# Residual and last scatter of a mixture of experts summed in the accumulator, layer 1 begun tile by tile, eight buffers for cached memory

### Which function is being tuned?

```python
for l in range(DEPTH):                                   # DEPTH = 2, D_MODEL = 1024
    mix = ...                                            # l = 0: HGRN2 and short conv; l = 1: GLA (q, k, v, g from x @ w_in_c)
    x = layer_norm(DN_ALPHA * x + mix, ln_g[l, 0], ln_b[l, 0])
    x = layer_norm(DN_ALPHA * x + memory_attention(x, mem_k[l], mem_v[l], w_mq[l], w_mo[l]), ln_g[l, 1], ln_b[l, 1])
    x = layer_norm(DN_ALPHA * x + hier_moe(x, ...), ln_g[l, 2], ln_b[l, 2])

def memory_attention(x, mem_k, mem_v, w_mq, w_mo):       # 4 heads of 256
    q = (x @ w_mq).reshape(bsz, T, MEM_HEADS, MEM_HD)
    p = softmax(einsum('bthd,bmhd->bhtm', q, mem_k) * MEM_HD ** -0.5)
    return einsum('bhtm,bmhd->bthd', p, mem_v).reshape(bsz, T, -1) @ w_mo

# hier_moe: each token goes to the best of 4 groups and there to the best 2 of 8 SwiGLU experts (1024 -> 512 -> 1024)
```

### What does the change do?

- `ACC` starts as ALPHA * X (GpSimd, after the second norm) instead of zero. For the last gang TensorE sums, for each tile, `ACC` by an identity and the scatter of `Y` into two PSUM banks; VectorE's norm reads these banks, without a step for the residual. This norm goes through the tiles in the order 0, 1, sample.
- Layer 1 begins with v: each tile is transposed and multiplied with v's weights as its norm ends; then q, k, g, g1. The 18 filling matmuls ahead of it are gone, and the order of the dense weights is q, v, k, g, g1, v1.
- Keys and values have eight places; the two new ones are in `MEMB`. All eight sample scores come before the prompt's second tile, and the sample's softmax before the prompt's second.
- The results are stored from SyncE's queue instead of GpSimd's.

```diff
-         {"q": 0, "k": 512, "g": 2048, "g1": 2560, "v": 1024, "v1": 1536})
+         {"q": 0, "v": 1024, "k": 512, "g": 2048, "g1": 2560, "v1": 1536})
...
+    def tile_order(inst):
+
+        return ORDER if inst % 3 else list(range(TT))
+
+    FINAL = (2, 0, 4)
...
-    HOMES = 6
+    HOMES, FRESH = 8, 6
...
-        KV = [r.take(2 * D) for _ in range(HOMES)]
+        KV = [*[r.take(2 * D) for _ in range(FRESH)], MEMB[:, 0, 0:2 * D], MEMB[:, 0, 2 * D:]]
...
@@ SyncE
-                    elif i == HOMES:
+                    elif i == FRESH:
                         while n < end:
                             used(n - SLOTS)
                             load_dense(n)
                             n += 1
-                    if HOMES <= i < HOMES + DB:
+                        sp.wait_ge(S("pipe_full"), number(("fill", l)))
+                        sp.wait_ge(S("memk_out"), 16 * (l + 1))
+                    if i >= HOMES:
                         sp.wait_ge(S("ssc"), count_at("ssc", l, i - HOMES + 1))
-                    elif i >= HOMES + DB:
-                        sp.wait_ge(S("pv_done"), count_at("pv_done", l, i - HOMES - DB + 1))
                     sp.dma_start(KV[i % HOMES], I["memory"][l, i]).then_inc(S(f"kv_in{i % HOMES}"), 16)
...
+            for n, t in enumerate(tile_order(LNS)):
+                sp.wait_ge(S("ln_done"), 3 * (LNS - 1) + n + 1)
+                dst = O["y_prompt"][0, t * P:(t + 1) * P, :] if t < PT_ else O["y_sample"].rearrange("b t d -> (b t) d")
+                sp.dma_start(dst, X[0:ROWS[t], t, :]).then_inc(S("y_out"), 16)
+            sp.wait_ge(S("y_out"), 16 * TT)
...
@@ GpSimd
-                pool.memset(ACC, 0.0)
                 pool.memset(PWT, 0.0)
                 st.tell(pool.memset(Y, 0.0), S("zeros"))
...
+                for n, t in enumerate(ORDER):
+                    pool.wait_ge(S("ln_done"), 3 * (1 + 3 * l) + n + 1)
+                    st.tell(pool.tensor_scalar(ACC[0:ROWS[t], t, :], X[0:ROWS[t], t, :], ALPHA, None, ALU.mult), S("acc_base"))
...
@@ TensorE, attention
-                for b in range(HOMES):
+                for b in range(DB):
                     sample_scores(b)
                 prompt_scores(1)
                 prompt_turn(0)
-                for b in range(HOMES, DB):
-                    sample_scores(b)
-                prompt_values(0)
-                prompt_turn(1)
                 pe.wait_ge(S("sp_ready"), count_at("sp_ready", l, 1))
                 for i in range(MT_):
                     last = tr(ps[:, 5, i * P:(i + 1) * P], SS[:, i * P:(i + 1) * P], ident)
                 last.then_inc(S("spt_ps"), 1)
+                prompt_values(0)
+                prompt_turn(1)
...
@@ TensorE, MoE, behind the loop
-                pe.wait_ge(S(f"y_sb{l}"), rm1 * GANGS + (GANGS + 1))
-                pe.wait_ge(S(f"pwt_sb{l}"), rm1 * GANGS + (GANGS + 1))
-                scatter(rm1 * GANGS + GANGS, range(SCATTERS))
-                pe.wait_ge(S(f"acc{l}"), rm1 * (GANGS * SCATTERS) + (GANGS + 1) * SCATTERS)
+                def final(t, j):
+
+                    return ps[0:ROWS[t], FINAL[t] + j, :]
+
+                pe.wait_ge(S(f"acc{l}"), rm1 * (GANGS * SCATTERS) + GANGS * SCATTERS)
+                for t in range(TT):
+                    if t == 1:
+                        pe.wait_ge(S(f"xg_a{l}"), rm1 * GANGS + (GANGS + 1))
+                        pe.wait_ge(S(f"xg_d{l}"), rm1 * GANGS + (GANGS + 1))
+                    for j in range(2):
+                        mm(final(t, j), ident[0:ROWS[t], 0:ROWS[t]], ACC[0:ROWS[t], t, j * HALF:(j + 1) * HALF], start=True, stop=False)
+                    if t == 0:
+                        pe.wait_ge(S(f"y_sb{l}"), rm1 * GANGS + (GANGS + 1))
+                        pe.wait_ge(S(f"pwt_sb{l}"), rm1 * GANGS + (GANGS + 1))
+                    for j in range(2):
+                        last = mm(final(t, j), PWT[:, cols(t)], Y[:, j * HALF:(j + 1) * HALF], start=False, stop=True)
+                    last.then_inc(S("final"), 1)
...
@@ TensorE, layers
-                run_jobs(("in", l))
                 if l == 0:
+                    run_jobs(("in", l))
                     pe.wait_ge(S("const_in"), 16)
+                else:
+                    for t in range(TT):
+                        xt = jobs["xt", 3 * l][2 * t:2 * t + 2]
+                        run_jobs(("xt", 3 * l), xt)
+                        pe.wait_ge(S("pipe_free"), xt[-1][0] + 1)
+                        run_jobs(("in", l), jobs["in", l][t:t + 1])
+                    run_jobs(("in", l), part(("in", l), after="v"))
...
-                if l + 1 < DEPTH:
-                    for _ in range(18):
-                        mm(ps[:, 2, 0:NT], ones[:], carry[:], start=True, stop=True)
-                    run_jobs(("xt", 3 + 3 * l))
...
@@ ScalarE, attention
                 prompt_exp(0)
+                act.wait_ge(S("smax"), count_at("smax", l, 1))
+                st.tell(fn(SS, ps[:, 4, 0:MEM], ACT.Exp, bias=small[:, 0, 0:1], accum_out=small[:, 1, 0:1]), S("sexp"))
                 prompt_turned(0)
                 prompt_exp(1)
-                act.wait_ge(S("smax"), count_at("smax", l, 1))
-                st.tell(fn(SS, ps[:, 4, 0:MEM], ACT.Exp, bias=small[:, 0, 0:1], accum_out=small[:, 1, 0:1]), S("sexp"))
...
@@ VectorE, norm
-                for n, t in enumerate(ORDER):
+                for n, t in enumerate(tile_order(inst)):
                     R = ROWS[t]
                     x = X[0:R, t, :]
-                    if src is not None:
-                        step(stt(x, x, ALPHA, src[0:R, t, :], ALU.mult, ALU.add))
+                    total = x
+                    if inst % 3 == 0:
+                        dve.wait_ge(S("final"), count_at("final", (inst - 1) // 3, n + 1))
+                        total = ps[0:R, FINAL[t]:FINAL[t] + 2, :].rearrange("p a n -> p (a n)")
...
-                        ins = dve.bn_stats(stat[0:R, j, :], x[:, j * HALF:(j + 1) * HALF])
+                        ins = dve.bn_stats(stat[0:R, j, :], total[:, j * HALF:(j + 1) * HALF])
...
-                    step(stt(x, x, mv[0:R, 0:1], GB[0:R, 0, :], ALU.subtract, ALU.mult))
+                    step(stt(x, total, mv[0:R, 0:1], GB[0:R, 0, :], ALU.subtract, ALU.mult))
...
@@ VectorE, attention
                 prompt_max(0)
                 prompt_norm(0)
-                prompt_max(1)
                 dve.wait_ge(S("ssc"), count_at("ssc", l, DB))
...
-                prompt_norm(1)
                 dve.wait_ge(S("sexp"), count_at("sexp", l, 1))
                 step(dve.reciprocal(small[:, 1, 1:2], small[:, 1, 0:1]))
                 tell(ts(SS, SS, small[:, 1, 1:2], None, ALU.mult), S("sp_ready"))
+                prompt_max(1)
+                prompt_norm(1)
...
@@ VectorE, MoE
                 dve.wait_ge(S("zeros"), l + 1)
+                dve.wait_ge(S("acc_base"), count_at("acc_base", l, TT))
...
-                for n in range(SCATTERS):
-                    dve.wait_ge(S(f"scat{l}"), rm1 * (GANGS * SCATTERS) + (GANGS * SCATTERS + n + 1))
-                    add_scattered(n)
-                dve.wait_ge(S(f"acc{l}"), rm1 * (GANGS * SCATTERS) + (GANGS + 1) * SCATTERS)
```

More of the change, by code:

```diff
@@ L288, in plan_xt @@
         def plan_xt(inst):
-            plan(("xt", inst), *[("xt", t, h) for t in (ORDER if inst % 3 == 2 else (0, PT_, 1)) for h in range(2)])
+            plan(("xt", inst), *[("xt", t, h) for t in ORDER for h in range(2)])
         for l in range(DEPTH):
-            for name, _ in in_cols[l]:
+            for name in (("f", "q", "g", "v", "bg", "cg", "h"), ("v", "q", "k", "g", "g1", "v1"))[l]:
                 stage = ("fill" if name in ("bg", "cg", "h", "v1") else "in", l)
-                if name[0] != "v":
+                if l and name == "v":
+                    for t in range(TT):
+                        plan(("xt", 3 * l), *[("xt", t, h) for h in range(2)])
+                        plan(stage, ("tok", name, t))
+                elif name[0] != "v":
                     plan(stage, *[("feat", name, c) for c in range(4)])
@@ L309, in build @@
             plan_xt(2 + 3 * l)
-            if l + 1 < DEPTH:
-                plan_xt(3 + 3 * l)
         def number(stage, name=None):
@@ L356, in build @@
             pmax=PT_, pexp=PT_, pr_ready=PT_, prt_ps=PT_, prt_sb=PT_, po_ps=PT_, oa_ready=TT, pv_done=DB,
-            memk_out=16, logits=TT, assigned=1, ranks=1, counts=1, rounds_known=1, gdiff=1, gexp=1)
+            memk_out=16, logits=TT, final=TT, acc_base=TT, assigned=1, ranks=1, counts=1, rounds_known=1, gdiff=1, gexp=1)
         def count_at(name, l, n):
@@ L558, in _ @@
                 pool.wait_ge(S("oa_ready"), count_at("oa_ready", l, TT))
-                pool.memset(ACC, 0.0)
                 pool.memset(PWT, 0.0)
                 st.tell(pool.memset(Y, 0.0), S("zeros"))
-            for n, t in enumerate(ORDER):
-                pool.wait_ge(S("ln_done"), 3 * (LNS - 1) + n + 1)
```

(39 more changed lines are left out.)

### Where does the old version spend its time?

How to read it: one execution, slowest core, us unless ns; L and a number is a source line. 1 busy time by engine, 2 the same in 40 slices (tenths; PEclk the granted TensorE clock), 3 DMA queues, 4 the chain that set the end, 5 groups by cost and what they waited for, 6 DMA issues and landing times.

```text
span 1706.4 us, 20982 instructions
## 1 busy us (share of the span) xinstructions
PE 1427.8 (84%) x8820; PEld 722.6 (42%) x8820; DVE 378.3 (22%) x896; ACT 232.5 (14%) x456; POOL 96.4 (6%) x188
## 2 busy tenths in 40 slices
PE   8999999998687677678799999999997767776773
PEld 6675557453232132223575555475533212321330
DVE  1144431241110111011410443301511011101105
ACT  2222112111000010000122221012110000000100
POOL 2122100000000000000011220000000000000000
PEclk9999999999988899888899999999999888978987
DMA  9334645959999999999524435459699999999992
GB/s 359 143 126 131 224 185 244 395 207 429 427 426 429 429 426 429 428 427 428 240 99 148 143 112 175 161 230 376 253 384 427 428 428 428 428 429 427 428 429 120
DMA packets 60093, 536.84 MB, mean 315 GB/s; under 512 B 5534, under 2 KB 22974, under 8 KB 26880
## 3 DMA queue, kind: packets, MB, share of 16 engines
q1 hardware_dynamic: 56368, 523.80, 74.6%
q0 software_dynamic: 1936, 5.88, 1.1%
q10 hardware_dynamic: 1728, 6.29, 1.0%
HBM read 523.46 MB, written 12.49 MB: 314 GB/s over the span
## 4 chain that ended last, share of the span: by engine, by line
PE 48%; DMA 47%; DVE 3%; ACT 1%; issue 1%; SPq 0%; POOL 0%; ACTq 0%; DVEq 0%
DMA W<-in_experts 45%; PE ps L608 13%; PE ps L657 7%; PE ps L636 7%; PE ps L919 5%; PE ps L623 2%; PE ps L899 2%; PE ps L757 1%; PE ps L582 1%; DMA scr<-in_memory 1%; PE ps L690 1%; PE ps L787 1%; PE ps L673 1%; PE ps L779 1%; PE ps L596 1%
## 5 line engine op out<-in xcount | busy, mean ns | idle before, releaser
L919 PE MATMUL ps<-W,scr 128*32 128x512 f32 x1536 | 216.9, 700 | 94.4 <-DMA W<-in_experts 92.2
L608 PE MATMUL ps<-XT,W 128*128 128x288 f32 x896 | 225.5, 414 | 11.4 <-DMA W<-in_first 8.0
L608 PEld LDWEIGHTS ps<-XT,W 128*128 128x128 f32 x896 | 172.6, 194 | 61.0 <-issue 8.3
L1512 DVE TENSOR_TENSOR scr<-scr,ps 128x512 f32<-128x512 f32 x16 | 11.0, 688 | 712.1 <-PE ps L919 712.1
L919 PE MATMUL ps<-scr 128*32 128x512 f32 x768 | 108.8, 695 | 67.0 <-DMA scr<-in_experts 67.0
L899 PE MATMUL ps<-scr,X 128*128 128x128 f32 (+1 forms) x864 | 160.6, 316 | 0.0
L919 PEld LDWEIGHTS ps<-W,scr 128*32 128x32 f32 x1536 | 47.6, 121 | 241.2 <-DMA W<-in_experts 144.2
L899 PEld LDWEIGHTS ps<-scr,X 128*128 128x128 f32 (+1 forms) x864 | 124.4, 196 | 54.4 <-issue 20.4
L919 PE MATMUL ps<-MEMB,scr 128*32 128x512 f32 x768 | 112.5, 731 | 24.2 <-DMA MEMB<-in_experts 24.2
L636 PE MATMUL ps<-W,MEMB 128*128 128x512 f32 x256 | 113.4, 596 | 0.5 <-ACT XT L1007 0.5
L919 PEld LDWEIGHTS ps<-scr 128*32 128x32 f32 x768 | 23.4, 117 | 144.3 <-DMA scr<-in_experts 101.9
(11 more groups left out here) (256 smaller groups left out, 1193.1 us busy)
## 6 DMA issues: line engine op xcount, KB each, us to landing
W<-in_experts SPq DMA_DIRECT2D x96, 2048.0 KB, 35.5
scr<-in_experts SPq DMA_DIRECT2D x48, 2048.0 KB, 36.2
MEMB<-in_experts SPq DMA_DIRECT2D x48, 2048.0 KB, 32.7
W<-in_dense SPq DMA_DIRECT2D x32, 2048.0 KB, 9.3
scr<-in_memory SPq DMA_DIRECT2D x32, 1024.0 KB, 10.4
out_gla_s<-scr SPq DMA_DIRECT2D x8, 512.0 KB, 3.1
GB<-in_ln_g ACTq DMA_DIRECT2D x6, 512.0 KB, 4.3
GB<-in_ln_b ACTq DMA_DIRECT2D x6, 512.0 KB, 5.5
```

The costliest lines, as they stand in the source:

```text
L608: last = mm(bank[:, 0:NT], w[:, k, a:a + P], XT[:, k, :], start=(k == 0), stop=(k == KC - 1))
L919: last = mm(ps[j * CAP:(j + 1) * CAP, bank, :], x[:, k, j * CAP:(j + 1) * CAP], w[:, j, i, c * HALF:(c + 1) * HALF], start=(part % 4 == 0 ...
```

### What were the times without the change?

| | |
|---|---|
| time, median of 3 (lowest to highest) | 1716.79 us (1712.63 to 1717.51) |
| the profiled execution: its time, its span | 1708.22 us, 1706.4 us |
| busy: TensorE, VectorE, ScalarE, GpSimd | 84%, 22%, 14%, 6% |
| granted TensorE clock, mean | 0.928 |
| chain of waits, share by engine | PE 48%, DMA 47%, DVE 3%, ACT 1%, issue 1% |
| largest pieces of the chain | DMA W<-in_experts 45%, PE L608 13%, PE L657 7%, PE L636 7% |

### What did the forecast say?

It took the two expert stages, where TensorE waits for the weight stream, as most of the time and unchanged. End 10, seam 10.5 and attention 2 sum to 22.5 us off 1716.8: 1694 us, range 1683 to 1706.

### What happened to the run time?

Run time went down by 1.7%.

The changed kernel took 1685.05 us (median of 4 runs, 1684.79 to 1685.44), the kernel before 1715.39 us in the same comparison (4 runs, 1712.63 to 1717.51): a ratio of 0.9826, 95% interval 0.981 to 0.9841. The kernel before scatters more than the changed one. In the two later comparisons its median was 1710.82 us (1704.71 to 1717.61) and 1708.93 us (1704.39 to 1713.0), 13 runs each. Of the 30 us some 5 to 6 thus hang on which runs of before are taken; the spans of the two profiled executions, 1706.4 and 1683.0 us, differ by 23.4.

A forecast was written before the change was run, and what follows sets the result against it.

The forecast's parts named there:

- the seam: From layer 0's last expert unit to layer 1's first scores: 17 us gained, 5.5 and about 1 lost, so 10.5 us.
- the attention: Attention of both layers: the loads of the last two values leave the chain, 1 us a layer gained.
- the end: After layer 1's last expert units: earlier norm without residual step 8 us, final store 2 us, together 10 us gained.
- The norm's part: Last norm: tile 0 summed at about 1680.2, three tiles of 4.19 us end near 1692.8 instead of 1700.85, 8 us gained.
- The store's part: Final store from SyncE's queue instead of GpSimd's: 2 us gained of the 5.5 us up to the span's end.
- v's place: Start of layer 1: v runs between the norm's tiles, no longer behind g1; 17 us gained, q starts 5.5 us later.
- The 1 us for VectorE's decays: Layer 1's first scores: they now wait for VectorE's decays, about 1 us lost.
- The way to the other side: Layer 1's start without filling matmuls: TensorE's clock halves during v and q, time near 1727 us; chance of slower 0.04.
- the expert stages: Both layers' expert stages: TensorE waits for the weight stream, and that pace stays; no gain or loss counted.

### Why was the prediction right in its sum and wrong in its terms?

The main cause of the gain is the last scatter and the residual summed by TensorE in PSUM, which the norm reads there. With that alone put back on VectorE the kernel took 1696.41 us instead of 1685.05. With layer 1's old start put back as well (all tiles transposed, then q first and v last, behind the filling matmuls) it took 1705.38 us, 3.5 us less than the kernel before in the same comparison (1708.93). The rest is the store queue (2.6 us when the stores go back to GpSimd) and a little from the eight places for cached memory: they gave about 2 us a layer in the attention, but the expert units lost 1.7 and 1.4 us at their start.

The forecast was 1694 us, 22.5 less than before, in a range of 1683 to 1706; measured were 1685.05 us and 30.3 less. In the two profiled executions the spans differ by 23.4 us. That this comes so near the sum is partly luck: the seam, the attention and the end gave 1.7, 3.6 and 0.5 us more than forecast and the mixer of layer 1 another 1.7, while the expert units and the start of the kernel, of which nothing was forecast, took 6.6 back. The rest of the 30.3 lies in the base: later runs of the unchanged kernel had medians of 1710.82 and 1708.93 us, 24 to 26 us above the changed kernel.

- The end (10 us forecast: 8 by a norm that starts earlier and has no residual step, 2 by the store): 10.5 us measured, 29.2 to 18.7. The norm's part was 7.4 us instead of 8: its first step came 3.7 us behind the last expert unit instead of 3.0, as the identity matmuls of the first tile (1.92 us) outlast the copy of `Y` (1.02 us) that the scatter waits for. The store's part was 3.1 instead of 2. With the stores issued by GpSimd again the time from the last norm step to the span's end was 4.8 us instead of 2.4. The Trainium skill says under "Issuing engine by pattern" of "DMA: Bandwidth & Descriptors" that "HWDGE (sync/scalar) is generally faster"; from issue to landing the same store took 2.0 us from SyncE's queue and 2.2 from GpSimd's, which agrees. Most of the 2.4 us lies behind the landing and stays open.
- The seam between the layers (10.5 us forecast): 12.2 us measured. The forecast put v's matmuls into the gaps of the norm: q would start 5.5 us later, v would no longer stand between g1 and the first scores, 17 us gained, and 1 us would be lost as the scores wait for VectorE's decays. The step that failed is giving this gain to v's place. As a sum it nearly held: q started 32.4 us behind the last expert unit instead of 26.4, and the 16.8 us behind g1 shrank to 0.5. But shortening the norm alone closes the same gap: with v put back behind g1 and the sum left with TensorE, q started 17.8 us behind the last expert unit, and the seam took 114.3 us against 111.5. With VectorE's sum alone put back it took 114.9, and with both undone 123.4. So v's place is worth 2.8 us beside TensorE's sum, and 8.5 us without it.
- The seam's forecast was 1.7 us short mainly because q and k ran faster: 31.24 us instead of 33.10 for the same 128 instructions (granted clock 1.00 instead of 0.94). The 1 us for VectorE's decays didn't come either: VectorE's last step for them ended at 927.61, and the scores began at 927.82, right behind v1.
- The way to the other side (TensorE's granted clock halves when the filling matmuls go) didn't come: the granted clock was 1.00 from 816 to 887 us, against 0.92 from 814 to 881 before. The final matmuls, the transposes and v themselves fill TensorE, which was busy for 67.8 of these 71 us. With the sum back on VectorE and no filling, a part came: TensorE was busy for 1.9 of the 8.4 us ahead of v, and the first v tile took 9.26 instead of 7.15 us.
- The attention (1 us a layer forecast): the term was too small. It gained 1.9 us in layer 0, and 3.7 in layer 1, where the first profile of before was itself 2.0 us longer than a second one of the same kernel (127.8 against 125.8). The mechanism was right: the loads left the chain, and VectorE's late softmax of the second prompt tile took their place. With the old order of work and eight places, attention and routing took 123.7 and 123.6 us instead of 124.2.
- Not in the forecast, which let the expert stages keep their time: the expert units ran 1.6 and 2.4 us longer than in the first profile of before. The pace of the stream did stay: in layer 0, from the first wait for it to its last arrival, 414.5 us against 414.6. What grew lies ahead of that wait. The first 64 expert matmul instructions took 8.77 and 8.51 us in the two layers instead of 7.07, with a granted clock of 0.67 and 0.70 over their first 5 us instead of 1.00. Both profiles of the unchanged kernel have the 7.07 us, and every profile of the changed kernel and of its edits has 8.5 to 8.8, so these 1.7 and 1.4 us are a cost of the change. Of the changes that act ahead of layer 0's units, only the eight places with their loads are in all of these kernels. No run puts six places back, so the cause stays open.
- The start of the kernel was 2.6 us longer, which is no cost of the change: the second profile of the unchanged kernel shows 2.5 us of the same, and with the stores issued by GpSimd the changed kernel's start took 248.2 us, as short as in the first profile of before.

### What carries over to other kernels?

When two edits fill or shorten the same gap, price each with the other already in place, and run all four combinations: here, at the seam, they were worth 2.8 and 3.4 us as the second edit and 8.5 and 9.1 as the first. A sum that one engine adds from another's PSUM banks just before a norm can be accumulated by the matmul engine with an identity, ahead of the last operand: here 1.0 of the first tile's 1.9 us hid behind the copy of that operand, and the norm read the banks at the speed it had read the buffer. When a load leaves the chain of waits, look for the compute chain right behind it before counting the whole wait as gain, and then look at the stage behind it: here most of what the attention gained was lost again in the first expert matmuls.

### What did the runs show of the hardware?

VectorE's norm steps cost the same from PSUM as from SBUF: the step that subtracts the mean over 128 x 1024 values took 1.28 us reading `ps` in the changed kernel and 1.28 reading `X` before.

In the expert units, where TensorE waits for weights again and again, the same gather of 48 instructions took 15.0 us at half clock and 8.8 at full. Two stretches of the changed kernel (us, then busy us of PE, PEld, DVE, ACT and POOL, granted clock, DMA share, GB/s), the first inside the units, the second ahead of them:

```profile
543.60:558.50 14.90, 14.90 (x49) 11.33 (x48) 0.00 (x0) 1.88 (x2) 0.00 (x0) 0.50 1.01 430
```

```profile
365.40:374.10 8.70, 8.70 (x48) 6.80 (x48) 1.72 (x12) 0.60 (x1) 0.00 (x0) 1.00 0.00 1
```

The granted clock of 0.50 is the lower of its two levels, 1.2 GHz instead of 2.4; just before, from 522 to 540 us, TensorE had waited for expert weights four times, for 1.3 to 3.1 us each. The Trainium skill, "TensorE: Matmul & The Clock Gate", section "What's actually happening", puts it as "the default state is throttled, and activity releases the throttle"; the fall agrees. The release came late here: TensorE was busy through all of the 14.9 us at 0.50, and the clock rose only in the expert matmuls behind the gather (0.76 from 558.5 to 568.0, 1.00 from 568.0 to 575.0). In the stretch at half clock the gang's work overtakes the stream as the limit: the chain of waits leaves the DMA there, at 543.60, and comes back to it at 582.45. It cost that layer nothing that shows, as its stream took 414.5 us against 414.6 before.
